# An encoder layer on eight cores: sums ahead of a norm's products, y stored in two parts, and three loads and waits moved

### What does this kernel compute?

```python
h = _rmsnorm(x, norm1_g) * (1.0 + sc1) + sh1
q, k, v, u = jnp.split(h @ w_in, 4, axis=-1)
attn = _dilated_attention(q, k, v)           # windows (128,1), (512,4), (2048,16), merged
ssm = _s5_bidirectional(u, ...)              # scan both ways, y = y_f + y_b + d_skip * u,
                                             # g = gelu(y), g * sigmoid(g @ w_glu + b_glu)
mixed = jnp.concatenate([_rmsnorm(attn, attn_norm_g), _rmsnorm(ssm, ssm_norm_g)], -1) @ w_o
x = x + g1 * mixed
h = _rmsnorm(x, norm2_g) * (1.0 + sc2) + sh2
x = x + g2 * ((jax.nn.silu(h @ w1) * (h @ w3)) @ w2)
y = _rmsnorm(x, final_g)
```

### What was edited?

The projection's join no longer waits for the stores of u; the first eviction of the attention stage on ScalarE and on VectorE waits for them. The casts of w1 come behind the third v load, those of w3 behind the fourth. Half of the scan weights are loaded behind the third load of U. y is stored in two parts, the first 128 of 512 columns of all groups and then the rest, each with its own semaphore; the last stage's first load of y waits for the first part alone. The tiles of w_o and w2 stand at the end of the stage's memory, and their loads wait for the second part. In the last stage the sum of squares of the attention output is formed ahead of the four products of the SSM's norm.

```diff
@@ pool_a
-            for cc in range(4):
-                e.wait_ge(s_us[cc], 4 * 128)
@@ pool_b
             for p in range(1, 4):
-                if p == 2:
-                    n = 0
-                    for wsrc, wdst in ((w1, w1b), (w3, w3b)):
-                        for j in range(NFC):
-                            if n and n % 11 == 0:
-                                e.wait_ge(s_wffn, 16 * n)
-                            e.dma_start(out=wdst.ap()[j], in_=wsrc.ap()[...]).then_inc(s_wffn, 16)
-                            n += 1
                 if p >= 2:
                     e.wait_ge(s_pvB, NG * (p - 1))
                 v_load(e, p)
+                if p >= 2:
+                    wsrc, wdst = ((w1, w1b), (w3, w3b))[p - 2]
+                    for j in range(NFC):
+                        n = (p - 2) * NFC + j
+                        if n and n % 11 == 0:
+                            e.wait_ge(s_wffn, 16 * n)
+                        e.dma_start(out=wdst.ap()[j], in_=wsrc.ap()[...]).then_inc(s_wffn, 16)
@@ act_b and dve_b, ahead of the first eviction of pair 0
+        def u_stored(e):
+            for cc in range(4):
+                e.wait_ge(s_us[cc], 4 * 128)
@@ sp_c1
-                if qq == 0:
-                    for q4 in range(4):
+                if qq in (0, 2):
+                    for q4 in range(qq, qq + 2):
                         for dr in range(2):
                             qs = slice(16 * dr + 4 * q4, 16 * dr + 4 * q4 + 4)
                             e.dma_start(out=Wl[:, :, qs, :], in_=W_s.ap()[:, :, qs, :]).then_inc(s_wl[q4 // 2], 16)
@@ y_store
-            for i in range(k, 32, 2):
-                e.wait_ge(s_yfin, i + 1)
-                e.dma_start(out=y_s.ap()[16 * H_ORDER[i]:16 * H_ORDER[i] + 16].rearrange("c s n -> s c n"),
-                            in_=yall[:, H_ORDER[i], :]).then_inc(s_yst[k], 16)
-        def y_stored(e):
-            e.wait_ge(s_yst[0], 16 * 16)
-            e.wait_ge(s_yst[1], 16 * 16)
+            for part, done in ((slice(0, 128), s_yfst), (slice(128, 512), s_yst)):
+                for i in range(k, 32, 2):
+                    g = H_ORDER[i]
+                    e.wait_ge(s_yfin, i + 1)
+                    e.dma_start(out=y_s.ap()[16 * g:16 * g + 16, :, part].rearrange("c s n -> s c n"), in_=yall[:, g, part]).then_inc(done, 16)
@@ pool_e_small, t == 0
-                y_stored(e)
+                e.wait_ge(s_yfst, 16 * 32)
@@ pool_e
             pool_e_small(e, 0)
-            e.dma_start(out=wo_b[:], in_=w_o.ap().rearrange("(kc p) n -> p kc n", p=128)).then_inc(s_wo, 16)
...
             pool_e_x(e, 0)
+            e.wait_ge(s_yst, 16 * 32)
+            e.dma_start(out=wo_b[:], in_=w_o.ap().rearrange("(kc p) n -> p kc n", p=128)).then_inc(s_wo, 16)
             e.dma_start(out=w2_b[:], in_=w2.ap().rearrange("(j p) n -> p j n", p=128)).then_inc(s_w2, 16)
@@ dve_sn
+            e.wait_ge(s_sqf, 4 * t + 2)
+            dve_sum(e, wk[:, 0, :], s_sum)
             for c in range(4):
                 e.scalar_tensor_tensor(out=sn[:, c, :]...).then_inc(s_sn, 1)
-            e.wait_ge(s_sqf, 4 * t + 2)
-            dve_sum(e, wk[:, 0, :], s_sum)
```

More of the change, by code:

```diff
@@ L979, in pool_b @@
             for p in range(1, 4):
-                if p == 2:
-                    n = 0
-                    for wsrc, wdst in ((w1, w1b), (w3, w3b)):
-                        for j in range(NFC):
-                            if n and n % 11 == 0:
-                                e.wait_ge(s_wffn, 16 * n)
-                            e.dma_start(out=wdst.ap()[j], in_=wsrc.ap()[:, j * 128:(j + 1) * 128].rearrange(
-                                "(kc p) f -> p kc f", p=128)).then_inc(s_wffn, 16)
-                            n += 1
                 if p >= 2:
@@ L991, in pool_b @@
                 v_load(e, p)
+                if p >= 2:
[4 more added lines that the diff above has]
+                            e.wait_ge(s_wffn, 16 * n)
+                        e.dma_start(out=wdst.ap()[j], in_=wsrc.ap()[:, j * 128:(j + 1) * 128].rearrange(
+                            "(kc p) f -> p kc f", p=128)).then_inc(s_wffn, 16)
         def pe_b(e):
@@ L1048, in act_b @@
                         if kind == "d16":
-                            if p and u == 0 and bk == 0:
-                                e.wait_ge(s_addB, 8 * p)
+                            if u == 0 and bk == 0:
+                                if p:
+                                    e.wait_ge(s_addB, 8 * p)
+                                else:
+                                    u_stored(e)
                             e.activation(out=acc16[:, 1, 4 * u + 2 * bk:4 * u + 2 * bk + 2, :].rearrange("p r q -> p (r q)"),
@@ L1080, in dve_b @@
                         if kind == "d16":
+                            if p == 0 and u == 0 and bk == 0:
+                                u_stored(e)
                             e.tensor_copy(out=acc16[:, 0, 4 * u + 2 * bk:4 * u + 2 * bk + 2, :].rearrange("p r q -> p (r q)"),
@@ L1133, in build @@
         s_ysb = sem("s_ysb")
-        s_yst = [sem(f"s_yst{i}") for i in range(2)]
+        s_yfst = sem("s_yfst")
+        s_yst = sem("s_yst")
         with ExitStack() as pc:
@@ L1593, in build @@
         with ExitStack() as pe_:
-            w2_b = sb("w2_b", [128, NFC, D], BF16, pe_)
-            wo_b = sb("wo_b", [128, 8, D], BF16, pe_)
             wglu_b = sb("wglu_b", [128, 4, 512], BF16, pe_)
@@ L1618, in build @@
             gcol = sb("gcol", [128, 8], F32, pe_)
+            wo_b = sb("wo_b", [128, 8, D], BF16, pe_)
+            w2_b = sb("w2_b", [128, NFC, D], BF16, pe_)
             h_ps = [ps(f"ps_h{i}", [128, 512], F32, pe_) for i in range(4)]
```

### What did one profiled run look like?

One profiled execution on the slowest core, in us unless ns is written; L12 is line 12 of the kernel. 1 busy time (PEld: TensorE's weight loads), 2 busy tenths in 40 slices (PEclk: granted clock), 3 DMA queues, 4 the chain that ended last, 5 costly groups with the idle time before them and its releaser, 6 DMA issues.

```text
span 2941.1 us, 41996 instructions; the slowest of 8 cores (2915.4 to 2941.1 us)
## 1 busy us (share of the span) xinstructions
PE 2343.4 (80%) x13210; PEld 1279.1 (43%) x13404; DVE 1653.3 (56%) x3058; ACT 1076.2 (37%) x1598; POOL 493.7 (17%) x604
## 2 busy tenths in 40 slices
PE   6964899876875997948832169999998999999996
PEld 6962444433443554523412034444444444444443
DVE  4962666565663674737886346463636463636332
ACT  2004555545653775735731123232222222222210
POOL 1900112130223120026830100010101010000000
PEclk9999999988987796979976579999999999999998
DMA  5598456696663997176103965262625253535140
GB/s 135 156 271 195 115 140 157 157 207 236 240 229 96 143 152 207 31 182 188 44 15 104 198 142 142 63 196 65 195 63 189 70 182 76 179 80 172 44 165 29
DMA packets 218276, 415.48 MB, mean 141 GB/s; under 512 B 79952, under 2 KB 104944, under 8 KB 214096
## 3 DMA queue, kind: packets, MB, share of 16 engines
q1 hardware_dynamic: 109744, 255.78, 29.4%
q0 software_dynamic: 86944, 140.69, 22.3%
q10 hardware_dynamic: 21376, 16.32, 1.9%
HBM read 354.31 MB, written 94.27 MB: 153 GB/s over the span
## 4 chain that ended last, share of the span: by engine, by line
PE 54%; DVE 16%; DMA 13%; issue 8%; POOL 3%; ACT 2%; SPq 2%; ACTq 1%; DVEq 1%; POOLq 0%
PE ps_h L1781 18%; PE ps_mm L1805 10%; PE pj_ps L680 9%; DMA xt<-xoth 3%; DMA xt<-xext 3%; PE ps_acc L1024 2%; PE ps_mm L1758 2%; PE ps_mm L1756 2%; PE pj_ps L677 2%; PE ps_s L1007 2%; DMA w<-w3b 1%; DMA w1b<-w 1%; PE ps_ss L1743 1%; PE tp_ps L650 1%; PE ps_ss L1735 1%
## 5 line engine op out<-in xcount | busy, mean ns | idle before, releaser
L1781 PE MATMUL ps_h<-h2T,w 128*128 128x512 bf16 x2752 | 636.1, 386 | 20.8 <-DVE actT L2049 7.5
L680 PE MATMUL pj_ps<-hT,win_b 128*128 128x512 bf16 x1613 | 403.2, 393 | 52.3 <-DVE hT L786 29.8
L1781 PEld LDWEIGHTS ps_h<-h2T,w 128*128 128x128 bf16 x2816 | 278.4, 100 | 355.5 <-issue 51.4
L1805 PE MATMUL ps_mm<-actT,w_b 128*128 128x512 bf16 x1381 | 303.8, 379 | 1.4
L1875 ACT ACTIVATE silu<-ps_h 128x512 f32<-128x512 f32 x176 | 103.5, 592 | 430.6 <-PE ps_h L1781 430.6
L680 PEld LDWEIGHTS pj_ps<-hT,win_b 128*128 128x128 bf16 x1664 | 159.9, 101 | 225.1 <-issue 74.4
L2049 DVE TENSOR_TENSOR actT<-ps_h,silu 128x512 bf16<-128x512 f32 x176 | 120.8, 689 | 216.9 <-PE ps_h L1781 201.6
L710 ACT ACTIVATE sqj<-xt 128x1024 bf16<-128x1024 f32 x144 | 151.1, 1049 | 234.6 <-ACTq L136 150.1
L1040 ACT ACTIVATE pT<-ps_s 128x1024 bf16<-128x1024 f32 x192 | 194.6, 1023 | 93.1 <-PE ps_s L1007 87.4
L1805 PEld LDWEIGHTS ps_mm<-actT,w_b 128*128 128x128 bf16 x1408 | 137.9, 98 | 166.0
L721 ACT ACTIVATE hT<-tp_ps,modc,sc 128x512 bf16<-128x512 bf16 x192 | 148.7, 777 | 136.2 <-PE tp_ps L650 135.6
(11 more groups left out here) (235 smaller groups left out, 3425.7 us busy)
## 6 DMA issues: line engine op xcount, KB each, us to landing
xt<-xoth SPq DMA_DIRECT2D x24, 2048.0 KB, 9.7
w<-w1b SPq DMA_DIRECT2D x176, 256.0 KB, 3.0
w<-w3b SPq DMA_DIRECT2D x176, 256.0 KB, 3.3
wada<-w_ada SPq DMA_DIRECT2D x16, 1536.0 KB, 8.1
xt<-xext SPq DMA_DIRECT2D x12, 2048.0 KB, 18.2
Us<-ud POOLq DMA_DIRECT2D x128, 128.0 KB, 7.8
Uc<-Us SPq DMA_DIRECT2D x64, 256.0 KB, 4.0
xT<-xTown POOLq DMA_DIRECT2D x8, 2048.0 KB, 11.7
```

The costliest lines, as they stand in the source:

```text
L680: i = e.matmul(out=pj_ps[n % 4][:], lhsT=win_b[:, kc, col0:col0 + 128], rhs=hT[b][:, kc, :], start=(kc == 0), stop=(kc == 7))
L1781: i = e.matmul(out=h_ps[n % 4][:], lhsT=w13[k % 3][:, wi, kc, :], rhs=h2T[:, kc, :], start=(kc == 0), stop=(kc == 7))
L1805: i = e.matmul(out=bank[:], lhsT=w2_b[:, j, dc * 128:(dc + 1) * 128], rhs=actT[:, j, :], start=(j == 0), stop=(j == NFC - 1))
```

### What were the times without the change?

| what | value |
|---|---|
| time, median of 3 runs | 2944.37 us |
| the profiled execution's time | 2942.87 us |
| its span on the slowest core | 2941.1 us |
| TensorE products busy | 2343.4 us, 80% |
| VectorE busy | 1653.3 us, 56% |
| ScalarE busy | 1076.2 us, 37% |
| GpSimd busy | 493.7 us, 17% |
| the chain that ended last: TensorE, VectorE, DMA, issue | 54%, 16%, 13%, 8% |

### Did it help?

New time over old: 0.9943, so faster.

Over 20 runs each the median went from 2951.98 to 2941.28 us. Without the executions in which some of the cores ran at a lower clock and ended later, the changed kernel takes 0.9943 of the time before, interval 0.9923 to 0.9963: some 17 us less, where 50 had been forecast. The profiled execution's slowest core went from 2941.1 to 2926.2 us, TensorE's busy share from 80 to 81%.

The account below looks back on a forecast made before the run. The prediction took the kernel as bound by TensorE in the last stage and by transfers that end last at joins and stage starts. 3 + 13 + 4 + 9 + 21 = 50 us, from 2944 to 2894 us, range 2862 to 2925 us.

Parts of the forecast that it names:

- The join without u's stores: Join ahead of the attention stage: of the 4.38 us wait for u's last store, 3 us won, Pool's drain taking some.
- The third v load: Third head pair, attention: with half the weight casts behind it the v load should be early, winning 13 us.
- The scan weights in halves: Scan's start: a load of U stands with 21.48 us behind all scan weights; halving them wins only 4 us.
- The stores of y: Start of the last stage: needing only a quarter of y wins 9 us of the 35.17 us wait.
- way to end slower: Join after the scan: 2.2 us issue per piece of y makes it about 35 us later; time about 2960 us.
- The sums ahead of the products: Last stage: TensorE's 4.66 us idle goes, the broadcast moves forward some 2.8 us in seven tiles; 21 us with the first.
- The first tile's share: First tile of the last stage: about 2 us won from the earlier sums, part of the 21 us.
- possible bonus: TensorE in the last stage: a clock no longer falling after idle time would add to the 21 us; no size given.

### Why was the prediction wrong?

The time fell by 0.57%, to 0.9943 of before; forecast were 2894 us, 1.7% less, from five terms. The main cause of the outcome is one part, the v load ahead of the weight casts, which wins 25 us; with that part alone undone the kernel took 1.0002 of the time before. Against it, the last stage starts 15 us later with y stored in two parts, and the reordered sums, counted with 21 us, won 2. The five terms came to 4, 25, 0, -15 and 2 us, 16 in sum, where 3, 13, 4, 9 and 21 us, 50 in sum, had been counted. That the v load won 12 us more than counted is luck; it hid a part of the two large misses, 24 us at y's stores and 19 us at the sums.

**The join without u's stores: right.** For a join that no longer waits 4.38 us for the last store of u, 3 us were counted; the stretch from the last projection product to the first score product fell by 4.3 us, and Pool's drain did take up part of it, 9.90 us instead of 7.91 us. This part was not undone alone.

**The third v load: right in kind, half in size.** For the v load that the weight casts had held up, 13 us were counted, from the last transfer's row on the chain of waits, 12.73 us. That row is the piece of the chain behind the transfer's last issue, not the time TensorE stood. TensorE stood 17.30 us, and then ran 38 us at a granted clock of 0.57, which cost 8 us more. With the casts put back ahead of the load, 22.4 us of idle time and a clock of 0.59 came back.

**The scan weights in halves: 4 us counted, none won.** The third of the 32 passes over the chunk sums on VectorE starts 40.3 us behind attention's last product instead of 48.6 us, but the seventh at 67.3 us instead of 66.9 us. The second half of the weights now stands ahead of the fourth load of U, which the seventh pass needs, and the gain is lost there. The prediction named this and should have counted nothing.

**The stores of y: the wrong sign, and the largest miss.** 9 us were counted as won of the 35.17 us for which the last stage waited for y's stores; from the last addition into y to the last stage's first product it takes 15.2 us longer, 86.1 us. Stored whole again, with all else as changed, it takes 73.0 us, against 85 us on the same chip with the two parts. The step that failed is the judgement of the join and of the wait behind it. The prediction saw that each queue issues 32 pieces instead of 16 and that the join waits for them, and yet counted a gain. The join comes 12.1 us later, as 15 of the 16 pieces of the second part take 20.76 and 22.31 us to issue on the two queues behind the last addition. (The prediction's way to end slower, a join some 35 us later at 2.2 us a piece whatever its size, had the right direction; the pieces of 192 KB took some 1.4 us.) And little was to be won behind the join: the load of y needed only a quarter of y, but it is issued behind the loads of four other tiles of its queue and runs beside the rest of y, and it took 37.31 us after its issue, against 5.89 us before. In the kernel before, the last of those loads landed at 1643.9, 2.0 us behind y's stores, and y's load at 1651.0; in the changed kernel y's load landed 5.3 us behind that last load. By these times y's load could have come at about 1649 instead of 1651, an estimate: some 2 us were to be won from the wait of 35.17 us with y's load where it stands in its queue. With the second part issued behind the join the join came at 1.8 us and the first product at 51.4 us behind the last addition, and the kernel took 0.9815 of the time before. How far the queue's order and how far the sharing with y's stores make the loads ahead of y slow, and what y's load at the head of its queue would win, was not tried.

The Trainium skill, "DMA: Bandwidth & Descriptors", section "Issuing engines are not separate DMA queues", says that transfers from several engines run on the same 16 engines and interleave, and that issuing from several saves only issue time, "which is usually small relative to the DMA itself". The trace agrees with the first half: in the 34 us behind the changed kernel's join, Pool's queue moved 3.21 MB, SyncE's 2.14 MB and ScalarE's 1.08 MB. The second half holds for one piece, some 1.4 us of issue against 35 us from the last issue (1582.2) to the last landing (1617); but ahead of the join it is the issue that counts, and 15 pieces of it made 21 to 22 us. The Trainium skill, "Perfetto Trace Analysis", section "DMA Optimizations", says that splitting transfers may let the whole complete sooner where the DMA engines are generally idle. Here their busy share behind the join is 0.96 over 34 us, and the split lost.

**The sums ahead of the products: 21 us counted, 2 won.** 2.8 us a tile were counted, from the earlier broadcast of the inverse root, and 21 us with the first tile. The first tile's share came, 1.9 us. In the others (means of six tiles on eight cores) the mechanism was as said: the reduction, TensorE's products that add up the squares, starts 4.5 us earlier in the tile, the inverse root queues on VectorE behind the products of 5 us, and its broadcast starts 2.6 us earlier. The step that failed is to take this 2.6 us for time won: it is an instant of TensorE's queue, not work done. TensorE now stands 4.10 us there (in the tile shown), and the slow clock comes behind that wait instead of ahead of it, so by the output product 0.3 us of the 2.6 us are left, and longer waits for FFN weights (9.1 us in all instead of 3.0 us in the mean of the cores) take the rest: 150.7 us a tile against 150.5 us. The prediction held the slow clock for a possible bonus. It is a price that goes with the wait wherever the wait goes. With the four products moved behind the root as well, both waits and both slow stretches went in the tile shown: 145.2 us a tile, and 0.9818 of the time before.

**The range.** It ended at 2925 us because none of the five terms had a negative case in it, although the text itself gave the price of the issue of y's pieces.

### What carries over to other kernels?

When a wait is removed, follow the engine that waited to its next wait, and count only what is left there, clock included; here a reduction that came early won nothing, because what uses it stood in the same queue as before. Ahead of a join count the issue of transfers, not their landing: a split that lets one consumer start early paid here only when the other part was issued behind the join. Ahead of a load that waits, look for the loads that stand before it in its queue: here their landing was the next limit. And for a wait on a transfer read the idle time of the engine that waited and the clock behind it; the transfer's piece on the chain, 12.73 us, was half of the 25 us.

### What did the runs show of the hardware?

One wait of 17.30 us was followed by 38 us in which TensorE was busy for 37.94 us and still had a mean clock of 0.57; the clock cost 8 us on top of the wait. The time to issue a store went less by its size than by its place among the stores: in the kernel before, SyncE's first piece of 256 KB took 0.66 us and its last six 13.18 us, 2.2 us each, while two queues were issuing; in the changed kernel ScalarE's last piece of 64 KB and its first of 192 KB took 0.59 us each, and those of 192 KB from the third on 1.2 to 1.9 us; 32 pieces of 192 KB from SyncE alone took 56.68 us, 1.8 us each. In the 25 us in which the two queues issue the second part and the join has not come, the transfer engines move 181 GB/s at a busy share of 0.52; with the loads beside them the share is 0.96 and the rate 189 GB/s.

```profile
1577.34 0.66 SPq L1402 DMA_DIRECT2D y_s<-yall  x1
```
```profile
1558.55 0.59 ACTq L1411
1559.22 0.59 ACTq L1411
```
```profile
1558.00:1583.00 25.00, 0.00 (x0) 0.00 (x0) 0.62 (x3) 0.00 (x0) 0.00 (x0) 0.50 0.52 181
1583.00:1617.00 34.00, 0.00 (x0) 0.00 (x0) 0.09 (x2) 0.00 (x0) 8.07 (x13) 0.50 0.96 189
```

The first row is of the kernel before; the others are of the changed kernel.
